# Own phase of a streaming encoder step: key decays by biased Exp, memory rows scaled after the product

**Profile.** How to read it: one execution, slowest core, us unless ns; L and a number is a source line. 1 busy time by engine, 2 the same in 40 slices (tenths; PEclk the granted TensorE clock), 3 DMA queues, 4 the chain that set the end, 5 groups by cost and what they waited for, 6 DMA issues and landing times. The chain is left out here.

```text
span 1064.2 us, 17891 instructions; the slowest of 8 cores (1054.4 to 1064.2 us)
## 1 busy us (share of the span) xinstructions
PE 975.9 (92%) x7526; PEld 932.4 (88%) x7526; DVE 550.2 (52%) x709; ACT 447.9 (42%) x603; POOL 469.7 (44%) x314
## 2 busy tenths in 40 slices
PE   4879999999999999999978778999999996899896
PEld 4779999999989999899958778998999996899896
DVE  4424413253231623224436978652348898577786
ACT  5511142112330224204338723441665565688844
POOL 1364122421224221301115856530377774599963
PEclk9869999999999999999979879995999999899999
DMA  8667123012231022311038414641666675467663
GB/s 237 117 209 129 49 77 114 29 56 86 85 95 33 26 85 80 95 51 41 1 133 305 165 74 159 199 159 32 207 220 238 236 255 181 163 243 258 216 196 105
DMA packets 31549, 144.74 MB, mean 136 GB/s; under 512 B 6072, under 2 KB 12216, under 8 KB 17646
## 3 DMA queue, kind: packets, MB, share of 16 engines
q1 hardware_dynamic: 25774, 130.53, 37.9%
q0 software_dynamic: 4032, 11.96, 3.8%
q10 hardware_dynamic: 1664, 1.11, 0.3%
HBM read 134.67 MB, written 8.91 MB: 135 GB/s over the span
## 5 line engine op out<-in xcount | busy, mean ns | idle before, releaser
L291 POOL TENSOR_TENSOR weight_lo<-weight_stage,weight_hi 128x1024 fp32r<-128x1024 f32 (+2 forms) x65 | 212.7, 3273 | 268.4 <-ACT weight_hi L285 268.4
L356 PE MATMUL banks<-weight_hi,h_hi 128*128 128x256 f32 x800 | 229.6, 287 | 6.9 <-DMA fold_rows<-in_fold_rows 6.9
L358 PE MATMUL banks<-weight_hi,h_lo 128*128 128x256 f32 x800 | 225.6, 282 | 0.0
L357 PE MATMUL banks<-weight_lo,h_hi 128*128 128x256 f32 x800 | 224.5, 281 | 0.0
L356 PEld LDWEIGHTS banks<-weight_hi,h_hi 128*128 128x128 f32 x800 | 151.3, 189 | 8.7 <-DMA rows_after<-in_rows_after 7.1
L357 PEld LDWEIGHTS banks<-weight_lo,h_hi 128*128 128x128 f32 x800 | 152.1, 190 | 0.1
L358 PEld LDWEIGHTS banks<-weight_hi,h_lo 128*128 128x128 f32 x800 | 151.4, 189 | 0.0
L285 ACT ACTIVATE weight_hi<-weight_stage 128x2048 fp32r<-128x2048 f32 (+1 forms) x65 | 120.1, 1847 | 24.9 <-DMA weight_stage<-in_weights 19.2
L291 DVE TENSOR_TENSOR weight_lo<-weight_stage,weight_hi 128x1024 fp32r<-128x1024 f32 (+1 forms) x50 | 79.8, 1597 | 37.4 <-ACT weight_hi L285 36.4
L338 PE MATMUL banks<-own_h_parts,weight_hi 128*128 128x292 f32 x266 | 84.6, 396 | 15.2 <-POOL weight_lo L291 9.2
L291 POOL TENSOR_TENSOR weight_lo<-weight_stage,weight_hi_late 128x1024 fp32r<-128x1024 f32 (+1 forms) x23 | 66.8, 2906 | 40.5 <-ACT weight_hi_late L285 40.5
(11 more groups left out here) (399 smaller groups left out, 2501.1 us busy)
## 6 DMA issues: line engine op xcount, KB each, us to landing
weight_stage<-in_weights SPq DMA_DIRECT2D x76, 1024.0 KB, 5.4
weight_stage_late<-in_weights SPq DMA_DIRECT2D x18, 1024.0 KB, 5.3
weight_stage<-in_weights SPq DMA_DIRECT2D x12, 704.0 KB, 4.6
x_stage<-in_x_t SPq DMA_DIRECT2D x8, 521.0 KB, 6.7
cached_k_t<-in_cache_k_t POOLq DMA_DIRECT2D x4, 1024.0 KB, 7.1
cached_v<-in_cache_v POOLq DMA_DIRECT2D x4, 1024.0 KB, 5.7
weight_stage_late<-in_weights SPq DMA_DIRECT2D x4, 704.0 KB, 5.1
scratch_bias_row<-bias_rows SPq DMA_DIRECT2D x1, 1536.0 KB
```

Of the source, the lines that this page charges most:

```text
L291: return eng.tensor_tensor(self.low[slot][:, part], self.stage[slot][:, part], self.high[high][:, part].bitcast(F32), ALU.subtract)
L356: pe.matmul(out, xh[:, k, rows], wh[:, k, :], start=(k == 0), stop=False)
L357: pe.matmul(out, xh[:, k, rows], wl[:, k, :], start=False, stop=False)
L358: ins = pe.matmul(out, xl[:, k, rows], wh[:, k, :], start=False, stop=(k == KT - 1))
```

**Timings so far.**

| | us |
|---|---|
| median of 3 runs | 1067.91 (1064.41 to 1070.2) |
| the profiled execution, its time | 1066.02 |
| the profiled execution, its span | 1064.2 |
| TensorE matmul busy | 975.9 (92%) |
| VectorE, ScalarE, GpSimd busy | 550.2, 447.9, 469.7 |
| spans of the 8 cores | 1054.4 to 1064.2 |

**Task.**

```python
def _rmsnorm(x, g):
    y = x * lax.rsqrt(jnp.mean(x * x, axis=-1, keepdims=True) + RMS_EPS)
    return y * g

def _mem_kv(mem, g, w):                         # mem (1, 256, 1024), w (1024, 2048)
    kv = (_rmsnorm(mem, g) @ w).reshape(B, M, 2, MEM_HEADS, MEM_DH)
    return kv[:, :, 0], kv[:, :, 1]             # keys, values (heads moved in front)

def _hgrn_chunk(s0, q, k, logf, v):
    b = jnp.cumsum(logf, axis=2)
    decay = jnp.exp(where(causal, b[:, :, :, None, :] - b[:, :, None, :, :], -inf))
    scores = einsum('bhtsd,bhsd->bhts', decay * q[:, :, :, None, :], k)
    o = einsum('bhts,bhsv->bhtv', scores, v) + einsum('bhtd,bhdv->bhtv', q * exp(b), s0)
    b_last = b[:, :, -1:, :]
    s_new = exp(b_last[:, :, 0])[..., None] * s0 + einsum('bhsd,bhsv->bhdv', k * exp(b_last - b), v)
    return o, s_new
```

**Change tried.** The key decays exp(b_last - b) are no longer a VectorE subtraction and one ScalarE Exp over the tile: ScalarE computes them in 24 activations (3 segments by 8 heads) with scale -1 and the last column as the bias, at level 0. The memory rows are multiplied by the norm's weight only; the GpSimd multiply by rstd is gone. VectorE multiplies the keys by rstd as they leave PSUM (a ScalarE copy before), and ScalarE scales the values by rstd, in two activations for one. For the values, two small matmuls turn rstd into a column per row (MR, a new entry of the PSUM ring), which ScalarE copies to SBUF.

```diff
@@ names of the PSUM ring
-    names = ["DN0", "DN1"] + [f"HF{j}" for j in range(4)] + ["MM"] + [f"HQ{j}" for j in range(4)]
+    names = ["DN0", "DN1"] + [f"HF{j}" for j in range(4)] + ["MM"] + [f"HQ{j}" for j in range(4)] + ["MR"]
@@ ScalarE
             for j in range(1, 4):
                 product("HQ", j)
+            ps = R.ready(act, "MR")
+            R.freed(act.activation(flat(mrt[:]), ps[:, 0, 0:2 * MT], ACT.Copy), "MR")
+
             exps(0)
             exps(1)
-            act.wait_ge(mn_r, 2)
+            act.wait_ge(mn_r, 1)
             act.activation(mhi[:], mx[:], ACT.Copy).then_inc(mhi_r, 1)
...
             def mem_key(j):
-                n = f"MK{j}"
-                ps = R.ready(act, n)
-                R.freed(act.activation(flat(mk[:, 2 * j:2 * j + 2, :]), ps[:, 0, :], ACT.Copy), n)
                 g.round_w(act, SLAB_AT["MK", j] + AHEAD)
             def mem_value(j):
-                R.freed(act.activation(mv[:, :, j * SW:(j + 1) * SW], ps, ACT.Copy), n)
+                R.wait_freed(act, "MR")
+                for t in range(MT):
+                    ins = act.activation(mv[:, t, j * SW:(j + 1) * SW], ps[:, t, :], ACT.Copy, scale=mrt[:, t, 0:1])
+                R.freed(ins, n)
             for l in range(LEVELS):
                 if l < 4:
                     product("MQ", l, MD ** -0.5)
                 else:
                     mem_key(l - 4)
+                if l == 0:
+                    for s in SEGMENTS:
+                        for h in range(HEADS):
+                            ins = act.activation(kd[:, h, s], bb[:, h, s], ACT.Exp, scale=-1.0,
+                                                 bias=bb[:, h, s.stop - 1:s.stop])
+                    ins.then_inc(kexp_r, 1)
                 if l + 2 < LEVELS:
                     exps(l + 2)
-                if l == 1:
-                    act.wait_ge(dl_r, 3)
-                    act.activation(kd[:], kd[:], ACT.Exp).then_inc(kexp_r, 1)
@@ VectorE
             product("HQ", 3, qq)
-            for s in SEGMENTS:
-                w = s.stop - s.start
-                dve.tensor_tensor(kd[:, :, s], bb[:, :, s.stop - 1:s.stop].to_broadcast([P, HEADS, w]), bb[:, :, s],
-                                  ALU.subtract).then_inc(dl_r, 1)
             right(0)
             right(1)
+            def mem_key(j):
+                n = f"MK{j}"
+                ps = R.ready(dve, n)[:, 0, :].rearrange("p (t n) -> p t n", n=MEM)
+                dve.wait_ge(mrs_r, 1)
+                R.freed(dve.tensor_tensor(mk[:, 2 * j:2 * j + 2, :], ps, mrs[:].unsqueeze(1).to_broadcast([P, 2, MEM]),
+                                          ALU.mult), n)
             for l in range(LEVELS):
                 if l < 4:
                     product("MQ", l, mq, MD ** -0.5)
                 else:
+                    mem_key(l - 4)
                     g.rest_w_dve(dve, SLAB_AT["MK", l - 4] + AHEAD)
...
             dve.tensor_tensor(qq[:], qq[:], gg[:], ALU.mult).then_inc(qe_r, 1)
+            mem_key(3)
@@ GpSimd
             g.rest_w(pool, SLAB_AT["HQ", 0] + AHEAD)
-            pool.wait_ge(mrs_r, 1)
-            pool.wait_ge(mn_r, 1)
-            pool.tensor_tensor(mx[:], mx[:], mrs[:].unsqueeze(1).to_broadcast([P, KT, MEM]), ALU.mult)\
-                .then_inc(mn_r, 1)
             g.rest_w(pool, SLAB_AT["HQ", 1] + AHEAD)
@@ TensorE
             for j in range(4):
                 product("HQ", j)
+            pe.wait_ge(mrs_r, 1)
+            ps = R.take(pe, "MR")
+            for t in range(MT):
+                ins = pe.matmul(ps[:, 0, 2 * t:2 * t + 2], mrs[:, t * P:(t + 1) * P], g.ident[:, 0:2], start=True,
+                                stop=True)
+            ins.then_inc(g.full, 1)
```

More of the change, by code:

```diff
@@ L1344, in own_phase @@
     cmv = nc.alloc_sbuf_tensor_at("cached_mem_v", [P, MT, D], F32, offset=at)
-    mrs = g.sb("mem_rstd", [P, MEM], ctx=ctx)
+    mrs, mrt = g.sb("mem_rstd", [P, MEM], ctx=ctx), g.sb("mem_row_rstd", [P, MT, 2], ctx=ctx)
     mcol = g.sb("mem_norm_col", [P, KT], ctx=ctx)
@@ L1355, in own_phase @@
     (dsq_r, drs_r, y1_r, msq_r, mrs_r, mn_r, mhi_r, mlo_r, sig_r, gate_r, lf_r, b_r, d_r, e_r, xr_r, xl_r, zeroed,
-     dl_r, kexp_r, kd_r, qe_r, qexp_r, el_r, sown_r, hsq_r, hrs_r, hn_r, silu_r, mqe_r, nmx_r, mexp_r,
+     kexp_r, kd_r, qe_r, qexp_r, el_r, sown_r, hsq_r, hrs_r, hn_r, silu_r, mqe_r, nmx_r, mexp_r,
      mp_r, lbs_r, lbe_r, states_out, mem_out) = (g.sem(n) for n in (
@@ L1359, in own_phase @@
          "mem_hi_ready", "mem_lo_ready", "own_sigmoid", "own_gates", "own_log_forget", "log_decay_ready",
-         "differences", "decay_exps", "mixed_right", "mixed_left", "scores_zeroed", "last_differences",
+         "differences", "decay_exps", "mixed_right", "mixed_left", "scores_zeroed",
          "key_exp", "key_decayed_ready", "query_decayed", "query_exp", "chunk_decay_ready", "own_states_ready",
```

**After the run.** Run time went down by 0.63%.

The changed kernel takes 1060.14 us (median of 6 runs) against 1067.16 us for the kernel before beside it. The ratio is 0.9937, 95% interval 0.9913 to 0.996: 6.7 us less, between 4.3 and 9.3. One run of each kernel, 1080.76 and 1159.71 us, was in a slower state of the chip and does not enter the ratio.

The account below looks back on a forecast made before the run. TensorE was taken to bound the kernel where the change acts, except for three waits at the level loop's entry; 12.2 us removed less about 3 of new wait gives 9 us, 1067.9 to 1059 us, range 1053 to 1065.

Parts of the forecast that it names:

- The 5.9 us wait for the weight split: Level loop entry: TensorE's 5.9 us wait for MQ0's low weights from GpSimd goes with the 6.86 us memory-row multiply.
- The 5.1 us wait for the right factors: Level 0: TensorE's 5.1 us wait goes with the 7.29 us of VectorE differences directly ahead of the right factors.
- The 1.2 us wait for the first score bank: Level loop entry: TensorE's third standstill, 1.2 us, was counted among the time that can go.
- 12.2 us can go: Level loop entry: the three TensorE waits of 5.9, 5.1 and 1.2 us were all to go.
- A new wait of 2 to 3 us: At MQ1: its weight split still follows two GpSimd left factors, so TensorE was expected to wait 2 to 3 us.
- Some matmuls may leave the lower clock: Level loop entry: with the waits gone, some TensorE matmuls may run at a higher clock; no size given.
- the forecast 9 us: Whole kernel: 12.2 us of removed waits less about 3 us, taking 1067.9 to 1059 us.
- The 24 Exps take about 6 us and fit: ScalarE before the level 2 exponentials: 24 small Exps take about 6 us where it idled 12.27 us.
- The four key copies: Key copies moved to VectorE, about 0.6 us each, beside its weight splits.
- The forecast's strongest way to slower: Exps delay level 2, each level passes it on, MQ1's late split takes back the first wait: 1073 us; slower 0.06.
- The shift carries to the end: After the level loop entry TensorE rarely waits, so the time gained should last to the kernel's end.
- A second reading: Follow-up theories: right factors or late low part decides alone; its part alone gains 6 to 8 us, the other under 1.

**Why the prediction was right, and where it was not.**

The main cause: at the entry of the level loop TensorE waited for two other engines in turn, for GpSimd's half of a weight split that stood behind the multiply of the memory rows, and for VectorE's right factors that stood behind the differences of the key decays. The change takes the work ahead of both away. In the mean of the eight cores TensorE's waits up to the second of the seven levels fell from 12.8 to 5.8 us. The own phase gained 8.1 us; the kernel gained 6.7 (1060.14 us; 1059 was forecast).

- *The 5.9 us wait for the weight split goes with the multiply.* Right. With the memory rows' part of the change alone TensorE reached its first score product 5.4 us earlier, as in the full change; with the new key decays alone it did not move. VectorE's half of that split took 2.86 us and not its undisturbed 1.2, as it ran beside GpSimd's half, but TensorE did not wait for it.
- *The 5.1 us wait for the right factors goes with the 7.29 us of differences.* Right for that wait: 0.5 us were left on core 0. But the 7.29 us were for the most part not work. With the differences moved to where GpSimd was idle for part of them, two of the three took 0.28 and 0.16 us, against 2.4 and 2.3 before beside GpSimd's splits. The right factors now stand in that place and are held in turn (4.41 us for the two, 3.58 before).
- *The 1.2 us wait for the first score bank goes too, so that 12.2 us can go.* This step failed. VectorE copies the first scores behind the right factors, a sum and a split; with TensorE earlier, that wait grew to 3.7 us on core 0 and to 3.4 to 3.7 in all. On core 0 the waits of the entry fell from 12.2 to 6.1 us, where the forecast left 3.
- *A new wait of 2 to 3 us stands at the next weight product, because GpSimd's split follows two left factors.* The size was near, the owner wrong: that split ended at 614.57 us, 2.5 before the product began; the score bank was what it waited for.
- *Some matmuls may leave the lower clock.* It was said and not priced. On core 0 it was nearly half of the gain: one weight product took 4.2 us for 7.0 and the level 0 products 2.05 for 3.79, about 5 of the 11 us by which level 1 started earlier. In the mean of the eight cores it was 2.0 us beside 6.9 of waits, as the product behind level 0 ran slower than before (6.3 us for 5.2). The faster matmuls made up for the waits that stayed, so it is partly luck that the forecast 9 us met 8.1 in the own phase.
- *The 24 Exps take about 6 us and fit.* Right: 5.51 us, with 2.53 us of idle time left behind them on core 0. The four key copies that moved to VectorE took 0.66 to 0.69 us each, for about 0.6. The forecast's strongest way to slower, that they delay level 2 and every level hands the delay on, did not come about.
- *The shift carries to the end.* It did not quite. It carried through the own phase, but the feed-forward took 85.3 us for 83.4, with an interval of over 6 us between two of its products in 7 of 8 cores against 1. With the two small rstd matmuls and their copy added alone to the kernel before, 6 of 8 cores showed that interval; with those left out of the changed kernel, 3 did. Over all profiles it is in 25 of 32 cores with them and in 8 of 32 without. The trigger itself stays open.

A second reading, that only one of the two waits counts and the other is slack, fell: the key decays alone gave 0.9978 of the time before and the memory part alone 0.9967, own-phase gains of 2.7 and 2.9 us. They add to less than the 8.1 of both. The traces show why in part: with the memory part alone the right factors still cost 4.7 to 6.9 us, and with the decays alone the split still cost 4.5 to 5.9. Moving the same work behind the critical items, without removing any, gave 0.9954 of the time and 3.0 us of the own phase: the first level difference of VectorE, beside the moved multiply, took 5.73 us (1.36 in the changed kernel), and TensorE waited 3.3 to 4.9 us for the query sums behind it.

**What to carry to other kernels.**

Where an in-order engine feeds the bounding one, price the work by what stands behind it in that engine's queue: TensorE never waited for the multiply itself, but 5.9 us for the split behind it. When one wait is removed, look for the next item that the same feeder owes to the bounding engine; here it took back 2.5 us at the score bank. A wait of TensorE can also have a price in clock, which a sum of waits leaves out: 2.0 us here in the mean of the cores, 5 on core 0. So look at all cores before one of them is taken for the kernel.

**What the runs showed of the hardware.**

- Two-input operations of VectorE on SBUF were held while GpSimd ran one of its own there. The 128x1024 split took 1.21 to 1.23 us alone, 2.86 beside one GpSimd operation and 5.03 beside the multiply, which on core 1 before ended at 599.39 us, 1.1 us before the split did. A difference of 128x16 took 0.16 us alone and 2.3 beside a GpSimd split. The Trainium skill, SBUF — State Buffer, section SBUF: two separate sides, says that the pair of ports shared by the two engines is an exclusive lock held for a whole instruction; by that rule the split runs its own 1.2 us after the multiply, and the trace agrees.
- The granted clock went to 1.2 GHz behind both long waits of the entry (0.50 from 608 to 613 and from 622 to 625 us on core 0 before; 1.00 from 597 to 601 and from 635 to 640). A matmul of 292 columns then took 0.54 us for 0.34.
- Of two neighbouring cores (0 and 1, 2 and 3, 4 and 5, 6 and 7) one enters the own phase later than the other, by 3.8 to 8.0 us at the scan, in all eight profiles; which of the two it is changes from one profile to the next. A part of it is a load: the 1.2 MB of the own columns landed after 5.2 to 6.2 us on the earlier core of each two and after 8.0 to 10.4 us on the later one. In the kernel before the scans of the eight cores begin between 587.28 and 596.14 us, so one core before and another core after are compared from an instruction of the phase, such as the scan, and not by the clock of the trace.
